# An HGRN2 and gated-convolution block on eight cores: a reordered start, an earlier conv gate, and DMA transposes of the later x tiles and keys

### What does this kernel compute?

```python
h = rmsnorm(x, norm_gain)
proj = h @ w_in                       # 1024 -> 4096 columns
q, f_logit, i_in, z_a, u, gate_b, gate_c, z_b = split(proj, 8)   # 512 each
f = lb + (1 - lb) * sigmoid(f_logit)
k = 1 - f
# chunks of 64 tokens, b = cumulative log f in the chunk, g its last value
q_dec, k_inv, k_end = q * exp(b), k * exp(-b), k * exp(g - b)
o = causal(q_dec @ k_inv.T) @ v + q_dec @ state      # v is i_in
state = exp(g) * state + k_end.T @ v
o_a = grouped_rmsnorm(o, 4 heads) * silu(z_a)
y_b = gate_b * causal_conv3(gate_c * u)
o_b = grouped_rmsnorm(y_b, 8 groups) * silu(z_b)
out = rmsnorm(x + concat(o_a, o_b) @ w_out)
```

### Which lines change?

It has five parts. The beginning runs the forget gate head by head (both halves of a head together), makes the values of block 0 by head, so that two go through VectorE and two through ScalarE, squares and normalises tiles 4 to 7 at other places, and leaves the key transposes of block 0 to stage 0. The loads of tiles 4 to 7 are put ahead of some of the weights. The x tiles 8 to 15 are transposed from xn (or from em, used as a second pair of homes) straight into hT by DMA transposes that SyncE issues. The keys of blocks 1 to 3 are transposed into ktok in the same way, a head at a time. In each stage, taps and gate_y of conv part 0 come ahead of the last scan on VectorE.

```diff
@@ SyncE
+            def transpose_x(t):
+                sp.wait_ge(v_xn, t + 1)
+                if t % 4 == 0:
+                    sp.wait_ge(ps.full, ps.get((GZB, t // 4 - 2, 3))[1])
+                i = t % 4
+                sp.dma_start_transpose(out=hT[t // 4 % 2][:, :, i * 128:(i + 1) * 128],
+                                       in_=xn_home(t)).then_inc(d_hT[i], 16)
+            def transpose_k(j, h):
+                if h == 0:
+                    sp.wait_ge(sx.full, sx.get(("u", j - 1, 3))[1])
+                sp.wait_ge(v_kinv, 4 * j + h + 1)
+                sp.dma_start_transpose(out=ktok[:, :, h * 128:(h + 1) * 128],
+                                       in_=kinv[:, h, :]).then_inc(d_kt[h], 16)
...
                 load_xo(j, 2)
+                if j + 1 < NB:
+                    for h in range(4):
+                        transpose_k(j + 1, h)
                 load_xo(j, 0)
                 load_xo(j, 1)
+                if j + 2 < NB:
+                    for i in range(4):
+                        transpose_x(4 * j + 8 + i)
                 load_xo(j, 3)
@@ TensorE
                 if g == GF and sub == 0:
-                    for t in (4 * j + 2, 4 * j + 3):
+                    for t in range(4 * j + (2 if j == 1 else 0), 4 * j + 4):
                         pe.wait_ge(*hT_ready(t))
...
-            for hf in range(2):
-                for h in range(4):
-                    forget_half(h, hf)
             for h in range(4):
-                first_values(h)
+                forget_half(h, 0)
+                forget_half(h, 1)
+            first_values(0)
+            transposes(4)
+            first_values(1)
+            first_values(2)
+            transposes(5)
+            first_values(3)
             inproj(0, GQ, 0)
-            transposes(4)
+            transposes(6)
             inproj(0, GQ, 1)
-            transposes(5)
+            transposes(7)
             inproj(0, GQ, 2)
             inproj(0, GQ, 3)
-            transposes(6)
-            k_tokens(0, 0)
-            transposes(7)
-            for i in range(1, 4):
-                k_tokens(0, i)
             for j in range(NB - 1):
                 for i in range(4):
-                    if j:
+                    if j == 0:
                         k_tokens(j, i)
                     inproj(j + 1, GF, i)
...
                 for i in range(4):
-                    if j + 2 < NB:
-                        transposes(4 * j + 8 + i)
                     outproj(j, i, 0)
                     outproj(j, i, 1)
             j = NB - 1
-            k_tokens(j, 0)
             inproj(j, GU, 0)
@@ ScalarE (copy_k of blocks 1 to 3 and copy_hT of tiles 8 to 15 go as well)
-            for h in range(4):
-                tanh_f(0, h)
-            for h in range(4):
-                log_f(0, h)
-            copy_v(0, 0)
-            copy_v(0, 1)
+            act.activation(out=pd[:, 24:25], in_=epsb[:], func=AF.Tanh).then_inc(a_tab, 1)
+            tanh_f(0, 0)
+            tanh_f(0, 1)
+            square_x(4)
+            tanh_f(0, 2)
+            tanh_f(0, 3)
+            log_f(0, 0)
+            log_f(0, 1)
+            square_x(5)
+            log_f(0, 2)
+            log_f(0, 3)
             exps(0, 0)
-            copy_v(0, 2)
-            copy_v(0, 3)
-            square_x(4)
+            copy_hT(4)
+            first_v(2)
+            square_x(6)
             exps(0, 1)
-            square_x(5)
+            first_v(3)
+            square_x(7)
             exps(0, 2)
-            copy_hT(4)
+            copy_hT(6)
             exps(0, 3)
-            square_x(6)
-            square_x(7)
-            copy_hT(6)
@@ VectorE, beginning
+            normalise(4)
+            first_v(0)
             scan(0, 0)
+            first_v(1)
+            normalise(5)
             scan(0, 1)
+            copy_hT(5)
+            normalise(6)
             scan(0, 2)
             k_inverse(0, 0)
+            q_decayed(0, 0)
+            normalise(7)
             scan(0, 3)
-            normalise(4)
             k_inverse(0, 1)
-            normalise(5)
+            q_decayed(0, 1)
+            copy_hT(7)
             k_inverse(0, 2)
...
@@ VectorE, stage j
                 head_norm(j, 0)
+                taps(j, 0)
+                gate_y(j, 0)
                 scan(j + 1, 3)
                 k_inverse(j + 1, 1)
-                taps(j, 0)
-                gate_y(j, 0)
-                k_inverse(j + 1, 2)
                 gate_u(j, 1)
                 update(j, 2)
+                k_inverse(j + 1, 2)
+                head_norm(j, 1)
                 taps(j, 1)
-                head_norm(j, 1)
                 gate_y(j, 1)
...
+                if j + 2 < NB:
+                    normalise(4 * j + 10)
                 conv_norm(j, 3)
+                if j + 2 < NB:
+                    normalise(4 * j + 11)
                 for k in z_order(j):
                     mix(j, k)
-                if j + 2 < NB:
-                    normalise(4 * j + 10)
                 residual(4 * j)
-                if j + 2 < NB:
-                    normalise(4 * j + 11)
@@ GpSimd
-            for i in range(8):
+            for i in range(4):
                 load_wp(i)
             load_x(4)
             load_x(5)
-            for i in range(8, 12):
+            for i in range(4, 8):
                 load_wp(i)
             pool.wait_ge(v_xn, 2)
             load_x(6)
             load_x(7)
+            for i in range(8, 12):
+                load_wp(i)
```

More of the change, by code:

```diff
@@ L75, in build_nc @@
         pp = sb("pp_sb", [128, 32], F32)
-        pd = sb("pd_sb", [128, 24], F32)
+        pd = sb("pd_sb", [128, 25], F32)
         cb = sb("cb_sb", [128, 256], BF16)
@@ L135, in build_nc @@
         d_out = [sem(f"d_out{i}") for i in range(4)]
+        d_hT = [sem(f"d_hT{i}") for i in range(4)]
+        d_kt = [sem(f"d_kt{h}") for h in range(4)]
         d_wo = sem("d_wo")
@@ L155, in build_nc @@
         v_mix, v_add, v_fin = sem("v_mix"), sem("v_add"), sem("v_fin")
+        v_v = sem("v_v")
         p_halo = sem("p_halo")
@@ L175, in x_ring, with xn_home @@
         def x_ring(t):
-            return (tr, ob, sx, sx)[t % 4] if t < 8 else tr
+            return (tr, ob, sx, sx)[t % 4]
+        def xn_home(t):
+            return xn[t % 2][:] if t < 8 or t % 4 < 2 else em[t % 2][:].bitcast(BF16)
         def o_ring(j, i):
@@ L189, in hT_ready @@
                 return (v_hT if t % 2 else a_hT), t // 2 + 1
-            return a_hT, t - 3
+            return d_hT[t % 4], 16 * (t // 4 - 1)
         def read(key):
@@ L203, in read @@
                 return hT_ready(4 * j + i)
-            return {GF: a_tanh, GV: a_v, GQ: v_q, GU: a_u, GGC: v_cu, GGB: v_y, "sc": v_scm, "o": v_on,
+            if kind == GV:
+                return (v_v, i + 1) if n <= 2 else (a_v, n - 2)
+            return {GF: a_tanh, GQ: v_q, GU: a_u, GGC: v_cu, GGB: v_y, "sc": v_scm, "o": v_on,
                     "so": a_ors, "sc2": a_crs, "k": a_kt}[kind], n
@@ L257, in transposes @@
                     ins = pe.transpose(out[:, d * 128:(d + 1) * 128],
-                                       xn[t % 2][:, d * 128:(d + 1) * 128], ident)
+                                       xn_home(t)[:, d * 128:(d + 1) * 128], ident)
                 ins.then_inc(ring.full, 1)
@@ L298, in first_values @@
             def first_values(h):
+                bank, prev = ps.put((GV, 0, h))
+                if prev:
+                    pe.wait_ge(*read(prev))
                 pe.wait_ge(d_wp[4 + h], 16)
                 for i in range(4):
[L302 to L307, removed]
                     for k in range(8):
-                        ins = pe.matmul(bank[:, h * 128:(h + 1) * 128], hT[0][:, k, i * 128:(i + 1) * 128],
+                        ins = pe.matmul(bank[:, i * 128:(i + 1) * 128], hT[0][:, k, i * 128:(i + 1) * 128],
                                         wp[:, 4 + h, k, :], start=(k == 0), stop=(k == 7))
-                    if h == 3:
-                        ins.then_inc(ps.full, 1)
+                ins.then_inc(ps.full, 1)
             def v_tile(j, i):
@@ L340, in scores @@
                     pe.wait_ge(v_q, 4 * j + 4)
+                    pe.wait_ge(v_kinv, 4 * j + 4)
                 for h in range(4):
@@ L350, in update @@
                 if i == 0:
-                    pe.wait_ge(a_v, 4 * j + 4)
-                pe.wait_ge(a_kt, 4 * j + i + 1)
+                    pe.wait_ge(a_v, 4 * j + 2)
+                if i == 0 and j == 0:
+                    pe.wait_ge(v_v, 2)
+                if j == 0:
+                    pe.wait_ge(a_kt, i + 1)
+                elif i == 0:
+                    for h in range(4):
+                        pe.wait_ge(d_kt[h], 16 * j)
                 for h in range(4):
@@ L473, in pe_program @@
             j = NB - 1
-            k_tokens(j, 0)
             inproj(j, GU, 0)
-            k_tokens(j, 1)
             inproj(j, GGC, 0)
-            k_tokens(j, 2)
             inproj(j, GGB, 0)
```

(86 more changed lines are left out.)

### What did one profiled run look like?

The page is one execution under the profiler, slowest core; times in us unless marked ns, Lnnn a source line. Parts: engine busy times, 40 slices in busy tenths (PEclk is TensorE's granted clock), DMA queues, the critical chain, the costliest instruction groups (busy, mean ns, idle before and its releaser), DMA issues.

```text
span 360.5 us, 6533 instructions; the slowest of 8 cores (355.1 to 360.5 us)
## 1 busy us (share of the span) xinstructions
PE 318.0 (88%) x1853; PEld 163.3 (45%) x1884; DVE 239.6 (66%) x408; ACT 228.8 (63%) x437; POOL 38.9 (11%) x94
## 2 busy tenths in 40 slices
PE   0299578998999999998999999989999999986992
PEld 0289243543444555554444545544444445542440
DVE  3524870688985664789975673979756568884455
ACT  3629944796777445897686447885664245786463
POOL 8510220001110021001120010000000111000000
PEclk9999698999999999999999999999999999998997
DMA  6999999995241423500233222000103244400114
GB/s 163 228 206 223 204 184 207 191 179 97 58 118 39 138 88 137 128 1 3 71 104 100 78 118 116 2 1 3 58 0 118 61 175 129 108 1 1 60 58 175
DMA packets 10258, 37.20 MB, mean 103 GB/s; under 512 B 1264, under 2 KB 1392, under 8 KB 9456
## 3 DMA queue, kind: packets, MB, share of 16 engines
q0 software_dynamic: 3744, 14.22, 21.0%
q1 hardware_dynamic: 6336, 22.55, 19.9%
q10 hardware_dynamic: 144, 0.02, 0.0%
HBM read 38.94 MB, written 8.39 MB: 131 GB/s over the span
## 4 chain that ended last, share of the span: by engine, by line
PE 66%; DVE 11%; issue 10%; ACT 9%; DMA 2%; DVEq 1%; POOL 0%; ACTq 0%; POOLq 0%
PE ps L294 35%; PE ps L399 14%; PE ps L319 6%; DMA xa<-x 2%; DVE xn L831 2%; PE ps L273 2%; PE ps L309 2%; PE tr L257 1%; ACT Rbf L627 1%; DVE bb L847 1%; PE tr L331 1%; PE sx L342 1%; ACT sa L528 1%; ACT sx L642 1%; ACT sa L682 1%
## 5 line engine op out<-in xcount | busy, mean ns | idle before, releaser
L294 PE MATMUL ps<-hT,wg 128*128 128x512 bf16 x625 | 145.4, 382 | 4.7 <-ACT sa L682 3.8
L294 PEld LDWEIGHTS ps<-hT,wg 128*128 128x128 bf16 x640 | 61.6, 98 | 74.6 <-issue 7.6
L294 PE MATMUL ps<-hT,wp 128*128 128x512 bf16 x217 | 54.0, 398 | 5.0 <-DVE yb L949 4.5
L399 PE MATMUL ps<-wout,mixT 128*128 128x512 bf16 x249 | 56.7, 379 | 0.9 <-DVE mixT L966 0.6
L399 PEld LDWEIGHTS ps<-wout,mixT 128*128 128x128 bf16 x256 | 24.7, 98 | 29.3 <-issue 2.2
L294 PEld LDWEIGHTS ps<-hT,wp 128*128 128x128 bf16 x224 | 21.9, 101 | 30.4 <-issue 9.9
L682 ACT ACTIVATE sa<-ps 128x512 f32<-128x512 f32 x32 | 18.7, 597 | 19.1 <-PE ps L294 15.6
L319 PE MATMUL ps<-wp,hT 128*128 128x512 bf16 x96 | 22.7, 379 | 0.0
L880 DVE CAST_PREDICATED scm<-cb_sb,sx 128x512 bf16<-128x512 uint16 x16 | 10.9, 686 | 17.7 <-PE sx L342 17.7
L627 ACT ACTIVATE Rbf<-Tst,dec 128x128 bf16<-128x128 f32 x60 | 19.0, 391 | 2.5 <-DVE Tst L897 2.5
L257 PE MATMUL tr<-cb_sb,xn 128*128 128x128 bf16 x80 | 6.9, 236 | 15.0 <-DVE xn L831 14.9
(11 more groups left out here) (135 smaller groups left out, 488.0 us busy)
## 6 DMA issues: line engine op xcount, KB each, us to landing
wg<-w_g POOLq DMA_DIRECT2D x5, 1024.0 KB, 45.2
xa<-x SPq DMA_DIRECT2D x9, 512.0 KB, 5.3
bb<-x SPq DMA_DIRECT2D x8, 512.0 KB, 3.9
on<-x SPq DMA_DIRECT2D x8, 512.0 KB, 5.8
out<-on SPq DMA_DIRECT2D x8, 512.0 KB, 2.7
out<-bb SPq DMA_DIRECT2D x7, 512.0 KB, 2.7
wp<-w_p POOLq DMA_DIRECT2D x12, 256.0 KB, 18.9
wout<-w_out POOLq DMA_DIRECT2D x1, 2048.0 KB, 71.4
```

The source lines that it names most:

```text
L294: ins = pe.matmul(bank[:], w, hT[j % 2][:, k, :], start=(k == 0), stop=(k == 7))
L399: ins = pe.matmul(bank[:], mixT[:, k, i * 128:(i + 1) * 128], wout[:, k, hf * 512:(hf + 1) * 512], start=(n == 0), stop=(n == 7))
```

### How long did it take before?

| | before |
|---|---|
| time, median of 3 runs | 362.12 us |
| the profiled execution's own time | 362.05 us |
| its span on the slowest core (core 6) | 360.5 us |
| spans of the 8 cores | 355.1 to 360.5 us |
| TensorE (PE) busy | 318.0 us, 88% |
| VectorE (DVE) busy | 239.6 us, 66% |
| ScalarE (ACT) busy | 228.8 us, 63% |
| GpSimd (POOL) busy | 38.9 us, 11% |
| chain that ended last, by engine | PE 66%, DVE 11%, issue 10%, ACT 9%, DMA 2% |

### What was expected?

The prediction took TensorE to set the pace, waiting for VectorE and ScalarE in the beginning. From 362 us it took 6 for the beginning, 7 for the transposes and 2 for the conv gate: 347 us, range 339 to 359.

### What happened to the run time?

The edit saved 2.3% of the run time.

The kernel after takes 353.51 us, the median of 4 runs (353.41 to 354.80), where the kernel before took 361.98 us in the same session. The ratio is 0.9772, with a 95% interval of 0.9745 to 0.9798: 8.5 us faster, inside the range and 6.5 us short of the 347 us that was forecast.

The account below looks back on a forecast made before the run.

Parts of the forecast that it names:

- TensorE sets the pace, so what leaves it is gained: After the load phase: TensorE is almost never idle, so work leaving its stream or waits ended are gained nearly in full.
- The transposes were put at 7 us: x and key transposes leaving TensorE: 5.5 and 4.6 us busy, counted as 8 us, less 1 for new waits.
- took 3 us off for overlap and new waits: Transposes leaving TensorE: part overlaps neighbours, so 8 us counted, less 1 for new waits.
- The DMA side fits: Behind the output projection, 14 us per block: overlapped 256 KB transposes, each about a 512 KB load's 5.3 us, fit.
- The feared 7 us each: DMA transposes run one after another, 28 us against 14; two blocks lose 14 us each, near 375 us; slower 0.13.
- The beginning was put at 6 us, 1 of it clock: Beginning, up to block 1's forget gate: new order gains 6 us, about 1 of it from a higher clock.
- the 50 forecast: Beginning: block 1's forget gate, reached at 55.78 us before, expected near 50 us.
- VectorE's chain bounded it: Beginning: inverse keys, scans, normalisations, value evictions and products make some 18 us of VectorE work after the first logarithm.
- the 5 us of waiting that the forecast hoped for: Beginning: the part of the 6 us gain not from clock; TensorE had waited 4.32 and 0.82 us before transposes.
- The conv gate was put at 2 us: Conv gate: TensorE waited 4.5 us for bank releases by its product; moving it ahead of the last scan returns 2 us.

### Why was the prediction right in direction and 6.5 us too bold?

**Main cause of the measured outcome.** The gain of 8.5 us has two parts of nearly equal size. With the new beginning alone the kernel took 357.6 us against 362.0 (4.4 us), and with the DMA transposes alone 357.0 us (5.0 us). The earlier conv gate adds nothing: the kernel after with VectorE's old order put back took 353.2 us against 353.5. The two parts alone sum to 9.4 us, and both without the gate's move gave 8.8; the difference is within the noise of about 1 us on each. In what follows a stage is the stretch of TensorE from one block's scores to the next block's, and the last block the stretch from the last scores to the output projection behind them.

**TensorE sets the pace, so what leaves it is gained.** Right in the middle of the kernel: with the transposes alone moved to the DMA the three stages took 76.8, 76.5 and 75.1 us instead of 79.1, 78.8 and 76.6. It failed in the last block, where TensorE came to the scores earlier than VectorE made the masks that its outputs need: 1.0 us of new waits, in a stretch that grew from 38.9 to 40.3 us between cores at full clock.

**The transposes were put at 7 us.** Measured 5.0. What was mis-sized is this term: the prediction took shares of 6.9 and 6.2 us of busy time, 10.1 us, and took 3 us off for overlap and new waits, with a row for neither. But the busy time of a group reaches into the next product: in the rows below the eight x transposes are busy for 0.61 us, and the product behind them starts after 0.45. What a group costs is the distance between its start and the start of the next product. TensorE's timeline of the kernel before shows both kinds:

```profile
131.51 0.61 PE L257 MATMUL tr<-cb_sb,xn 128*128 128x128 bf16 x8
131.96 3.62 PE L399 MATMUL ps<-wout,mixT 128*128 128x512 bf16 x16
...
141.26 0.39 PE L331 MATMUL tr<-cb_sb,kinv 128*128 128x128 bf16 x4
141.48 1.89 PE L294 MATMUL ps<-hT,wp 128*128 128x512 bf16 x8
```

Eight x transposes cost 0.45 us and four key transposes 0.22 us, so 8 x 0.45 + 12 x 0.22 = 6.2 us leave, not 8 to 10. The last block took 1.3 us of it back, as said. The output projection took some back too: the x transposes had stood where TensorE would have waited for its mixed input, and with them gone this wait shows, 0.3 us in each stage where before it showed in one stage only.

**The DMA side fits.** Right. Four transposes of 256 KB were issued in 5.3 us and landed 3.2 us after issue, in the 14 us of the output projection; no wait for them appears on TensorE. The feared 7 us each, for which the prediction had no row, did not happen. The Trainium skill, page "Advanced Engine Details and Errata", section "X-Bar Transpose (TRN2)", says that transpose DMAs are as fast as regular ones. The trace agrees only in part: a transpose of 256 KB landed 3.2 us after its issue and loads of 512 KB in the same stretch 3.8 to 4.8 us after theirs, so the transpose moved half the bytes in more than half the time, and each took 1.25 us of SyncE's time to issue.

**The beginning was put at 6 us, 1 of it clock.** Measured 4.4, with the larger share from the clock. Block 1's forget gate started at 51.5 us, near the 50 forecast, and TensorE had just waited 1.6 us for VectorE's inverse key, so VectorE's chain bounded it, as the prediction said. But before, TensorE had run part of that stretch at the lower of its two levels, 1.2 GHz instead of 2.4. Core 6 was granted 0.77, 0.75 and 0.89 of full speed in the mean of three windows from 36 to 58 us, and eight projections behind the 4.3 us wait took 3.6 us where the same eight take 1.9 us at full speed. When every wait of the old beginning was filled with matmuls that nobody reads, all cores stayed at full clock, and the stretch from the first forget matmul to the first scores fell from 43.0 to 41.4 us in the mean of the eight cores, the whole kernel from 362.3 to 360.4 us; with the new beginning this stretch took 40.1 us. So about 1.6 us is clock and 1.3 us is order of work. That order of work won less than the 5 us of waiting that the forecast hoped for: TensorE's waits summed to 7.8 us on core 6 before and 6.7 us on the slowest one after. The time counts the slowest core, and there more was won than in the mean. With the new beginning alone the latest core came to its first scores at 60.1 us instead of 64.2, which is 4.1 of the 4.4 us, and the low clock had cost the two latest cores of the kernel before 2.3 and 3.2 us.

**The conv gate was put at 2 us.** This step failed outright. The product and the taps of the first conv part were put ahead of VectorE's last scan, and the wait for that product did shrink, from 1.2 to 1.7 us a stage to 0.5. But a wait of 1.1 to 1.4 us a stage came in, for ScalarE's square of conv part 0: it stands in ScalarE's order behind an exponential, which waited 2.95 us for the inverse key behind the scan that had been put off. With the old order put back the stages were 1.8 us shorter.

**Why those 1.8 us did not show in the time.** In the kernel with the old order put back, TensorE was at its lower level for part of the last block, behind a 2.9 us wait: all eight cores show 0.82 to 0.90 in the mean of 320 to 330 us, and the block took 1.7 us longer. When the wait was filled with 13 unread matmuls, the clock stayed at 1.00 and the kernel took 351.3 us, against 353.2 us without. The same wait stands in the kernel after, where one core of eight has the drop, in the kernel before, where five have it, and in the kernel with the DMA transposes alone, where seven have it (one traced execution of each). So a part of the kernel after's gain is this clock too: its slowest core is without the drop, which had cost the slowest cores of the kernel before 1.5 to 1.7 us, and this covers the 1.3 us by which its last block grew. Why the clock drops there in one kernel and not in the other is open.

The Trainium skill, page "TensorE: Matmul & The Clock Gate", Part 1, has two states of a clock gate, one that passes all the pulses of a 2.4 GHz clock and one that passes half of them, set by how busy TensorE has been. The rows agree with these two levels: 3.6 us for eight projections of 512 columns on core 6 in the slow stretch and 1.9 us in the fast ones.

### What carries over to other kernels?

To price what leaves a pipelined engine, take the distance between starts in the timeline, not the busy time of its group. Before one operation on a shared engine is moved ahead of another, list who waits for the one that is put off, on every engine and behind every in-order queue. And where TensorE waits for a few microseconds, look at the clock of the stretch behind the wait on all cores: matmuls that nobody reads, put into every wait of that stretch and not only into the longest, show what the low clock costs.

### What was not expected of the hardware?

- Adding work made kernels faster. 36 unread matmuls in the beginning brought 362.34 to 360.36 us, and 13 in the last block made 351.3 us where the kernel without them took 353.2 us.
- Filling only the longest wait (4.3 us) moved the low clock on seven of eight cores from before 50 us to the window from 50 to 58 us (0.65 on core 6) instead of removing it, though the waits left were 0.8 to 1.0 us each.
- The cores differ. With the same program and nearly the same waits (7.5 to 7.8 us) the eight cores of the kernel before were at the first scores between 60.3 and 64.2 us, with granted clocks of 0.84 to 0.95 from 36 to 68 us. Since the slowest core counts, the clock's cost is that of the unluckiest one: 3.2 us behind the first query projection, where the mean was 1.8.
